# Two up-weight loads moved to the middle of the last attention head, and layer 0's block scaling one slot later, in a two-layer streaming encoder

### What is the reference?

```python
for l in range(DEPTH):                      # DEPTH = 2
    if l < N_A:                             # layer 0: differential attention over the whole past
        q, k, v = jnp.split(rmsnorm(h, g_attn[l]) @ w_a_qkv[l], 3, axis=-1)
        q, k = rope(q), rope(k)             # 8 heads, each of two halves of 64
        p = softmax(q1 @ k1.T) - lam * softmax(q2 @ k2.T)
        o = rmsnorm(p @ v, a_subln[l]) * (1.0 - lam0)
        h = h + o.reshape(nb, ns, D_MODEL) @ w_a_o[l]
    else:                                   # layer 1: band attention on shared keys and values
        ...
        o = softmax(q @ k_sh.T + bias) @ v_sh
        h = h + o @ w_b_o[j]
    h = h + square(relu(rmsnorm(h, g_mlp[l]) @ w_ff1[l])) @ w_ff2[l]
y = rmsnorm(h, g_final)
```

### What was edited?

Layer 0's block scaling (VectorE) and the DMA transposes behind it (SyncE) come three slots after a block's last slot in place of two. The request for layer 0's first up weights (W1, group 0) moves from the end of the last projection item, where it waited for the start of head 7, to slot 293, the 20th after the head's start; layer 1's moves from slot 162 to slot 171. Each still stands behind waits that make its buffer free.

```diff
@@ sync_program
-                for n in L0["done"][g - 2]:
+                for n in L0["done"][g - 3]:
                     turn_block(n)
@@ gpsimd_program, layer 0
                     if q == 135:
...
                         e.dma_start(out=Wo[0][:, 3:8, :], in_=wao_d[:, 3:8, :]).then_inc(*wo_in[0].up())
-
-                        e.wait_ge(pv_done.sem, pv_done.at(L0["head_at"][7]))
-                        e.wait_ge(prod_done.sem, prod_done.at(136))
-                        e.dma_start(out=W1[0][0][:], in_=wff1_d[0, 0]).then_inc(*w1_in[0].up())
                 for u in range(7):
                     if g == L0["cache_done"][u] + 1:
                         load_cache(u + 1)
+                if g == L0["head_at"][7] + 20:
+
+                    e.wait_ge(pv_done.sem, pv_done.at(L0["head_at"][7] + 18))
+                    e.wait_ge(prod_done.sem, prod_done.at(136))
+                    e.dma_start(out=W1[0][0][:], in_=wff1_d[0, 0]).then_inc(*w1_in[0].up())
@@ gpsimd_program, layer 1
-                if g == L1["head_at"][7] + 1:
-
-                    e.wait_ge(pv1_done.sem, pv1_done.at(L1["head_at"][7]))
+                if g == L1["head_at"][7] + 10:
+
+                    e.wait_ge(pv1_done.sem, pv1_done.at(L1["head_at"][7] + 8))
                     e.wait_ge(bias_done.sem, bias_done.at(biased[L1["head_at"][7]]))
                     e.wait_ge(w16_out[1].sem, w16_out[1].at(1))
                     e.dma_start(out=W1[1][0][:], in_=w1a16_d).then_inc(*w1_in[0].up())
```

### Where does the old version spend its time?

How to read it: one execution, slowest core, us unless ns; L and a number is a source line. 1 busy time by engine, 2 the same in 40 slices (tenths; PEclk the granted TensorE clock), 3 DMA queues, 4 the chain that set the end, 5 groups by cost and what they waited for, 6 DMA issues and landing times.

```text
span 2016.6 us, 43134 instructions; the slowest of 8 cores (2002.3 to 2016.6 us)
## 1 busy us (share of the span) xinstructions
PE 1854.7 (92%) x14888; PEld 948.9 (47%) x14888; DVE 828.0 (41%) x1912; ACT 774.3 (38%) x1085; POOL 679.2 (34%) x1257
## 2 busy tenths in 40 slices
PE   4799998998698999999999999989789999999997
PEld 2455555555343444444444455545334444444443
DVE  4666776657464121111124435556463111211134
ACT  5456655565453212121133326666543111121232
POOL 6645554545123423332243011011024223233332
PEclk9999999999799999999999999999799999999999
DMA  9756666664836214224054454454442403122012
GB/s 248 124 96 113 118 115 117 119 115 91 135 77 126 58 27 84 42 42 84 1 109 69 83 117 82 78 104 98 126 106 54 84 1 63 22 43 42 1 74 104
DMA packets 215154, 171.00 MB, mean 85 GB/s; under 512 B 155584, under 2 KB 197728, under 8 KB 210272
## 3 DMA queue, kind: packets, MB, share of 16 engines
q0 software_dynamic: 12192, 82.19, 21.7%
q1 hardware_dynamic: 200304, 77.15, 18.3%
q10 hardware_dynamic: 2448, 8.91, 1.4%
HBM read 176.42 MB, written 38.30 MB: 106 GB/s over the span
## 4 chain that ended last, share of the span: by engine, by line
PE 76%; DMA 8%; DVE 5%; issue 5%; POOL 3%; ACT 1%; SPq 1%; DVEq 0%; POOLq 0%; ACTq 0%
PE ps L1398 23%; PE pf L1380 12%; PE po L1380 12%; PE po L1314 5%; PE pf L1240 4%; DMA akv<-kv 3%; PE pf L1443 3%; PE pf L1447 3%; PE pf L1454 3%; PE ps L1277 2%; DMA B<-on 2%; PE ps L1491 2%; PE po L1525 2%; PE pf L1248 2%; PE pf L1422 1%
## 5 line engine op out<-in xcount | busy, mean ns | idle before, releaser
L995 DVE TENSOR_TENSOR h<-ps,h 128x1024 f32<-128x1024 f32 x136 | 166.6, 1225 | 731.9 <-PE ps L1398 731.9
L1143 ACT ACTIVATE pt<-ps 128x1024 bf16<-128x1024 f32 (+2 forms) x312 | 299.6, 964 | 224.6 <-PE ps L1277 165.5
L1162 ACT ACTIVATE rl<-po 128x512 f32<-128x512 f32 (+1 forms) x160 | 84.8, 532 | 490.4 <-PE po L1380 484.3
L1240 PE MATMUL pf<-wqkv,A 128*128 128x384 bf16 x1088 | 229.0, 330 | 8.2 <-DVE kv L893 5.2
L744 POOL TENSOR_TENSOR h1a<-rl 128x512 bf16<-128x512 f32 (+1 forms) x160 | 147.9, 927 | 255.0 <-ACT rl L1162 253.3
L744 POOL TENSOR_TENSOR h1b<-rl 128x512 bf16<-128x512 f32 (+1 forms) x160 | 145.1, 912 | 254.7 <-ACT rl L1162 253.8
L1314 PE MATMUL po<-vx,pt 128*128 128x129 bf16 x2176 | 176.6, 223 | 37.3 <-DVE oc L903 36.7
L1209 ACT ACTIVATE pt<-ps 128x768 bf16<-128x768 f32 (+2 forms) x184 | 154.2, 866 | 96.6 <-DVE ps L1028 49.3
L1314 PEld LDWEIGHTS po<-vx,pt 128*128 128x128 bf16 x2176 | 127.2, 99 | 90.0 <-issue 85.0
L1162 ACT ACTIVATE rl<-pf 128x512 f32<-128x512 f32 (+1 forms) x160 | 85.3, 533 | 153.6 <-PE pf L1380 138.5
L1099 ACT ACTIVATE jk<-h 128x1024 bf16<-128x1024 f32 x68 | 71.8, 1056 | 154.2 <-DVE h L995 92.9
(11 more groups left out here) (141 smaller groups left out, 2514.1 us busy)
## 6 DMA issues: line engine op xcount, KB each, us to landing
akv<-kv SPq DMA_DIRECT2D x136, 128.0 KB, 3.4
y<-ys SPq DMA_DIRECT2D x17, 512.0 KB, 2.6
cv<-cavx POOLq DMA_DIRECT2D x8, 1040.0 KB, 16.7
ck<-cakt POOLq DMA_DIRECT2D x8, 1024.0 KB, 11.0
w1b<-w_ff POOLq DMA_DIRECT2D x4, 2048.0 KB, 12.6
w2b<-w_ff POOLq DMA_DIRECT2D x4, 2048.0 KB, 12.7
h<-x ACTq DMA_DIRECT2D x13, 512.0 KB, 15.1
wqkv<-w_a_qkv POOLq DMA_DIRECT2D x16, 384.0 KB, 8.5
```

The lines of the kernel that those rows point to most:

```text
L995: e.tensor_tensor(h[:, t, :], PS[k % 2][:].rearrange("p a n -> p (a n)"), h[:, t, :], ALU.add).then_inc(*hadd_done[l].up())
L1143: e.activation(out=PT[g % 3][:, :, 0:n], in_=PS[g % 2][:, :, 0:n], func=AF.Exp, scale=0.125).then_inc(*exp_done.up())
L1162: e.activation(out=RL[fc % 2][:, 0:n], in_=ring4(k)[:, 0:n], func=AF.Relu).then_inc(*relu_done[l].up())
L1240: ins = e.matmul(PF[:, q % 2, 0:384], A[:, kc, t * 128:(t + 1) * 128], W[u % 2][:, kc, :], start=(kc == 0), stop=(kc == 7))
```

### What were the times without the change?

| | us |
|---|---|
| runs | 2018.26, 2022.24, 2127.83 (median 2022.24) |
| profiled execution, its own time | 2018.72 |
| span of its slowest core (core 3) | 2016.6 |
| spans of the eight cores | 2002.3 to 2016.6 |
| TensorE busy in core 3 | 1854.7 (92%) |
| VectorE, ScalarE, GpSimd busy | 828.0, 774.3, 679.2 |

### What was expected?

Gains fall ahead of MLPs that TensorE bounds, so nothing gives them back: -12 -2 -8 -6 +1.5 = -26.5 us from about 2020 gives 1994 us, range 1984 to 2007.

### Did it help?

Run time went down by 0.74%.

The kernel after took 2006.67 us (median of 5 runs, 2000.76 to 2128.15) against 2022.24 before; by the ratio it is 0.9926 of before, 95% interval 0.9904 to 0.9948: about 15 us less, where 26.5 were forecast. The medians count the runs that a disturbed die made longer; the ratios, and the single times given further down, do not.

The account below looks back on a forecast made before the run.

Parts of the forecast that it names:

- the term of the scaling: Layer 0's heads: later scaling spares VectorE part of its 53.4 us wait for GpSimd's power, so TensorE's eviction waits shrink 6 us.
- a transpose held in flight until a load has landed: Start of layer 0's last head: transpose issued at 523.56 landed at 544.7, just after the 2 MB up-weight load; TensorE waits 13.5 us.
- About 12 of the 13.5 us go: Layer 0's last head, first output-projection product: its transposed-block wait loses about 12 us, plus some 2 us of half-speed products behind.
- The moved load, layer 1: Same wait in layer 1, 9.0 us: 8 us go; output weights and caches issued earlier still hold the transposes a little.
- New waits: Both layers, where the moved loads now fall: 1 to 2 us of new waits expected, counted as 1.5 us lost.
- The second wait for a transposed block in layer 0: The 5.2 us wait behind another weight load (w2a) stays, since its block is transposed behind that load either way.

### Why was the prediction right in direction and wrong in size?

The forecast was 1994 us, 26.5 under before: 14 us from layer 0's first up-weight load moved away, 8 from layer 1's, 6 from the scaling a slot later, 1.5 lost to new waits. The kernel took 2006.67 us, about 15 under before (ratio 0.9926, 0.9904 to 0.9948).

- **The main cause.** The gain comes from the two moved loads: without the later scaling slot they give 20 us (ratio 0.9902, 0.9879 to 0.9926). The later slot takes about 5 of them back. Alone, with both loads where they were, it makes the kernel slower: ratio 1.0063 (1.0044 to 1.0083), 13 us. The step that failed is the term of the scaling: forecast as 6 us gained, it measured about 5 lost beside the moves. The two intervals beside the moves overlap, so the size of these 5 us is loose; the stretches show their parts. Compared with the moves alone, layer 0's first seven heads are 7.4 us shorter (438.5 to 431.1), and the start of its last head to slot 303 is 9.7 longer (the sum of three stretches, 66.9 to 76.6); 2.4 more are layer 1's heads, which the change does not touch.
- **What of that term was right.** VectorE's wait for GpSimd's power fell from 53 to 54 us to 23 to 26, by core, TensorE's wait for evictions from 34 to 37 us to 23 to 30, and layer 0's first seven heads took 431.1 us in place of 438.7 (428.0 with the slot alone). That is the 6 us that were forecast, and a little more.
- **What it left out.** The same edit moves the DMA transposes of the finished attention blocks (256 query rows of a head) in SyncE's queue, from ahead of a projection item (one tile of 128 rows, whose keys and values SyncE stores) to behind it. I costed the engine and never asked what the queue would then meet. Some 16 us before the start of the last head one such store (128 KB) now leaves 0.9 us before the last head's K/V caches (2 MB) are requested and lands in 3.6 us; before, it was requested with them, landed in 15.0 us, and thereby held GpSimd, which needs its buffer, until the caches had landed. Freed, GpSimd requests the rest of the output weights (1280 KB) while the caches are in flight, and a block's transpose is in flight when the caches are requested. In seven of eight cores the caches land some 6 us later and the weights at 19 to 24 us after the head's start in place of 12 to 16 with the moves alone.
- **How that reaches TensorE.** Not as the prediction had it, by a transpose held in flight until a load has landed. That is what the kernel before shows: the transpose that the first output product needs was requested 8.4 to 9.9 us after the head's start and took 17.7 to 20.4 us in seven cores. After, it takes 2.3 to 3.2 us but is requested only at 19.7 to 24.3, as SyncE's queue has stood for 15.1 to 18.7 us at the issue of one transpose. The start of the head to the first output product takes 23.8 us against 17.3 with the moves alone. With the slot alone layer 0's first up weights are in flight there as well, the issue takes 27 to 29 us, and the stretch 46.4.
- **What shows that it is the order.** With VectorE's scaling as late as after, and only SyncE's blocks put back ahead of the items, the stretch is 15.6 us in the median, none over 17.3, and the kernel took 1994.58 and 1997.63 us. With the caches left out it is 14.7, with the rest of the output weights cut to a fifth 15.6. With the output weights made to wait for the caches it is 20.6: the overlap of the two loads is 3.2 us of a harm of 6.5 (counted from the moves alone) to 8.2 (from the blocks put back), and the rest goes with caches that land late. Why they land late is open.
- **The moved loads, layer 0.** "About 12 of the 13.5 us go": right for the moves alone. The start of the last head to the first output product fell from 28.5 to 17.3, 11.2 us, and the stretch behind it, from that product to slot 293, by 1.7 (28.3 to 26.6); 14 were forecast for both. In the kernel after only 4.7 and 0.3 of it arrive.
- **The moved load, layer 1.** 8 us forecast; the same stretch of layer 1 fell by 6.4 (16.0 to 9.6), by 5.8 with the moves alone, by 0.3 with the slot alone. 2.8 us of the 9 us wait remained in the slowest core, where the forecast left 1; what held it was not tested.
- **New waits.** Where layer 0's first up weights now land, ten slots take 24.8 us in place of 22.9; 1.5 was forecast for both layers. With the moves alone they take 23.0 and with the slot alone 22.9, so it takes both together (23.8 to 25.7 in the variants that have both). The second wait for a transposed block in layer 0, 5.2 us in the slowest core before, stayed as forecast (5.0 in the slowest core after).
- **Open.** Layer 1's heads took 1.8 us longer after; the other variants lie between 230.5 and 233.3, so this may be spread.

### What carries over to other kernels?

Moving a step by a slot moves its DMA request too: where a bulk load is requested nearby, list what is in each queue at that moment, before and after, as one 1.2 us transpose changed places here and the head's end grew by 6.5 us. When an engine waits for a transfer, read both when it was requested and when it landed: the same wait line stood for a transfer held in flight in one kernel and for one requested late in the other. Look for waits that order loads by accident: a store that landed late held a buffer and so kept two bulk loads apart, and a change meant to spare VectorE a stall removed that. Test the parts of a combined change alone; one of these was worth 20 us and the other cost 13.

### What did the hardware show that I had not expected?

- A small transfer of SyncE's queue that is requested together with a bulk load of GpSimd's can take as long as the load: a 128 KB store took 3.6 us when requested 0.9 us ahead of the 2 MB of caches, and 15.0 us when requested with them, landing 0.3 us behind the second cache. The Trainium skill, "DMA: Bandwidth & Descriptors", section "Issuing engines are not separate DMA queues", says that DMAs of all engines end on the same 16 DMA engines and interleave. The trace agrees that these engines are full while transfers of both queues are in flight (DMA share 1.05 to 1.18 in the stretches above); the store's landing, though, shows the wait of a whole load, not of a share.
- The issuing queue can stop as well: one transpose of core 7 took 15.09 us to issue, against 1.2, with six earlier stores and transposes not landed; with the caches left out no issue there took over 2.3 us.
- A bulk load can be late too, with the same requests in flight. In core 7 ck, asked for 0.3 us behind a block's transpose, took 16.3 us to land, and 8.3 before; cv took 20.8 and 14.0. It is not any transpose in flight that does it: before, the transpose of an item was requested 1.3 us ahead of ck and had not landed either, and ck took 7.9 to 10.9 us over the cores. Where the caches are loaded whole they land in two groups (5.5 to 7.7 us after the head's start, or -1.4 to 2.9); what picks one was not found.
